# Constant transposes on TensorE in the dispatch gaps and ahead of the output projection

## What was changed

A helper `keep_running(n)` issues n transposes of the constant tile `negm` into banks 0 and 1 of PS in turn, where nobody reads them. They wait for nothing and signal nothing. 36 are put between the logits' transposes and the wait for the picks, 56 between the counts and the wait for the one-hot rows, 40 between the slot products and the first gathered tile, in both layers; 100 are put between the channel variance's sums and the waits ahead of the output projection of layer 0. That makes 2 x 132 + 100 = 364.

```diff
--- before.py
+++ after.py
@@ -1736,6 +1736,10 @@
                             ins = pe.transpose(PS[:, b, q * P:(q + 1) * P], raw[:, t * WC + pr * P:t * WC + (pr + 1) * P], ident[:])
                         ins.then_inc(xp_ready, 1)
 
+            def keep_running(n):
+                for i in range(n):
+                    pe.transpose(PS[:, i % 2, 0:P], negm[:], ident[:])
+
             def channel_sums(c):
 
                 if c == 0:
@@ -1837,6 +1841,7 @@
                     ins = pe.transpose(PS[:, 5, t * 20:(t + 1) * 20], logits_half(t // 4)[:, t % 4 * P:(t % 4 + 1) * P],
                                        ident[0:20, 0:20])
                 ins.then_inc(sem("lt_ready"), 1)
+                keep_running(36)
                 pe.wait_ge(sem("oh_ready"), l + 1)
                 counts, both = PS[:, 3, 0:(TT + 1) * NEXP], rt(*BOTH)
                 pe.matmul(counts, lstrict[:], both, start=True, stop=False, skip_group_check=True)
@@ -1846,11 +1851,13 @@
                                     both[:, t * NEXP:(t + 1) * NEXP].unsqueeze(1).to_broadcast([P, n, NEXP]), start=False,
                                     stop=t == TT - 1, skip_group_check=True)
                 ins.then_inc(sem("cnwready"), 1)
+                keep_running(56)
                 pe.wait_ge(sem("avi_in"), l + 1)
                 for q in range(NPAIR):
                     ins = pe.matmul(PS[:, 4, 0:2 * NTILE], E["boh"][:, q, :], E["avi"][:, q].rearrange("p w i -> p (w i)"),
                                     start=q == 0, stop=q == NPAIR - 1)
                 ins.then_inc(sem("slots_ready"), 1)
+                keep_running(40)
 
             def moe(l):
                 def x_job(i):
@@ -2011,6 +2018,7 @@
                     ins = pe.matmul(bank(2 + h), ones[:], C["pb0"][:, c % 2, h * 512:(h + 1) * 512], start=c == 0,
                                     stop=c == CT - 1)
                 ins.then_inc(sem("var_used"), 1)
+            keep_running(100)
             pe.wait_ge(sem("ln_lo"), CT)
             pe.wait_ge(xp_dve, JOB_LO[JOB["o", 0, TT - 1]])
             output_and_router(0, KT, lambda: pe.wait_ge(sem("ln_lo"), 2 * CT))
```

## The program it belongs to

```python
def reference(x, mem, ...):
    for l in range(DEPTH):
        h = rms_norm(x, mix_norm_g[l])
        ...
        if l < N_A_LAYERS:
            mixed = conformer_conv(glu_in, conv_w[l], conv_ln_g[l], conv_ln_b[l])
        else:
            mixed = stick_breaking_attention(q_sb, sb_k, sb_v)
        mem_out = memory_attention(q_mem, mk, mv, mem_q_norm_g[l])
        x = x + jnp.concatenate([mixed, mem_out], axis=-1) @ w_out
        x = x + hier_moe(rms_norm(x, ffn_norm_g[l]), router_g_w[l], router_g_b[l],
                         router_e_w[l], router_e_b[l], moe_w_in[l], moe_w_down[l])
    return x

def conformer_conv(u, conv_w, ln_g, ln_b):
    ...
    c = layer_norm(c, ln_g, ln_b)
    return jax.nn.silu(c)
```

## Baseline

| | us |
|---|---|
| median of 3 runs | 1417.68 |
| the profiled execution's own time | 1417.68 |
| its span in the profile | 1415.9 |
| TensorE busy with matmuls (85% of the span) | 1197.6 |
| VectorE busy (62%) | 883.5 |
| ScalarE busy (46%) | 645.7 |
| TensorE waiting before L1842 for L1266, both layers | 11.7 |
| TensorE waiting before L1851 for L1302, both layers | 18.3 |
| TensorE waiting before the first gathered tile's L1862, both layers | 12.6 |
| TensorE waiting before L1722 for L1594, layer 0 | 12.6 |

### Its profile

One profiled execution on the slowest core, in us unless ns is written; L12 is line 12 of the kernel. 1 busy time (PEld: TensorE's weight loads), 2 busy tenths in 40 slices (PEclk: granted clock), 3 DMA queues, 4 the chain that ended last, 5 costly groups with the idle time before them and its releaser, 6 DMA issues.

```text
span 1415.9 us, 20695 instructions
## 1 busy us (share of the span) xinstructions
PE 1197.6 (85%) x7833; PEld 1020.5 (72%) x7833; DVE 883.5 (62%) x1675; ACT 645.7 (46%) x1124; POOL 249.4 (18%) x195
## 2 busy tenths in 40 slices
PE   3899797877599939999929999998999993999990
PEld 2788685444399828888719999886888983888870
DVE  5679759684623375777666436544783446677765
ACT  5455353444702325666635333346662132666740
POOL 1022031010000014666300000000000001465430
PEclk9999998989899969999959999998999995999995
DMA  6389696332060338999865100000005132899958
GB/s 196 105 195 201 129 186 131 67 60 49 13 237 31 114 88 307 392 379 371 301 223 193 61 31 23 23 1 16 1 1 196 56 142 95 295 383 376 385 217 356
DMA packets 97816, 234.44 MB, mean 166 GB/s; under 512 B 25493, under 2 KB 57239, under 8 KB 87736
## 3 DMA queue, kind: packets, MB, share of 16 engines
q1 hardware_dynamic: 57656, 158.46, 31.0%
q0 software_dynamic: 25056, 59.81, 16.1%
q10 hardware_dynamic: 15008, 14.87, 3.0%
HBM read 189.04 MB, written 49.28 MB: 168 GB/s over the span
## 4 chain that ended last, share of the span: by engine, by line
PE 74%; DVE 10%; issue 5%; DMA 5%; ACT 5%; SPq 0%; DVEq 0%; ACTq 0%; POOLq 0%
PE PS L1722 8%; PE PS L1724 8%; PE PS L1723 8%; PE PS L1893 8%; PE PS L1881 4%; PE PS L1882 4%; PE PS L1883 4%; PE PS L1862 4%; PE PS L1960 3%; PE PS L1962 3%; PE PS L1961 3%; PE PS L2103 2%; PE PS L1757 2%; PE PS L1699 2%; PE PS L1944 1%
## 5 line engine op out<-in xcount | busy, mean ns | idle before, releaser
L1722 PE MATMUL PS<-whi,hth_a 128*128 128x256 f32 x768 | 225.5, 294 | 24.7 <-DVE htl_a L1594 12.6
L1724 PE MATMUL PS<-whi,htl_a 128*128 128x256 f32 x768 | 219.6, 286 | 0.0
L1723 PE MATMUL PS<-wlo,hth_a 128*128 128x256 f32 x768 | 219.3, 286 | 0.0
L591 POOL DMA_INDIRECT xg<-hn,idx x62 | 64.6, 1042 | 785.3 <-DVE idx L1310 669.3
L642 ACT ACTIVATE whi<-wraw 128x2048 fp32r<-128x2048 f32 (+1 forms) x81 | 152.4, 1884 | 83.7 <-PE PS L1724 75.1
L1104 DVE TENSOR_TENSOR wlo<-wraw,whi 128x2048 fp32r<-128x2048 f32 (+1 forms) x81 | 182.7, 2257 | 9.5 <-ACT whi L642 9.5
L1722 PEld LDWEIGHTS PS<-whi,hth_a 128*128 128x128 f32 x768 | 148.2, 193 | 27.8 <-issue 14.4
L1723 PEld LDWEIGHTS PS<-wlo,hth_a 128*128 128x128 f32 x768 | 148.6, 193 | 1.9 <-issue 1.9
L1881 PE MATMUL PS<-whi,xth 128*128 128x256 f32 x496 | 146.8, 296 | 2.9 <-ACT xth L677 2.9
L598 POOL DMA_INDIRECT ybuf<-ysb,idx x62 | 136.2, 2197 | 65.9 <-DVE ysb L1337 27.4
L1724 PEld LDWEIGHTS PS<-whi,htl_a 128*128 128x128 f32 x768 | 147.8, 192 | 0.0
(11 more groups left out here) (284 smaller groups left out, 2633.7 us busy)
## 6 DMA issues: line engine op xcount, KB each, us to landing
wraw<-in_moe_w_in SPq DMA_DIRECT2D x62, 1024.0 KB, 8.7
dn<-in_moe_w_down SPq DMA_DIRECT2D x32, 512.0 KB, 9.7
hb<-in_moe_w_down SPq DMA_DIRECT2D x30, 512.0 KB, 9.9
cv<-hb POOLq DMA_DIRECT2D x21, 512.0 KB, 4.6
X<-in_x SPq DMA_DIRECT2D x16, 512.0 KB, 7.2
hn<-hb ACTq DMA_DIRECT2D x16, 512.0 KB, 2.7
yg<-ybuf SPq DMA_DIRECT2D x8, 1024.0 KB, 11.8
cv<-pb POOLq DMA_DIRECT2D x14, 512.0 KB, 5.9
```

What stands on the lines that cost most here:

```text
L1722: pe.matmul(o, hi(k)[:, tok], whi(n)[:, ws], start=k == 0, stop=False)
L1723: pe.matmul(o, hi(k)[:, tok], wlo(n)[:, ws], start=False, stop=False)
L1724: ins = pe.matmul(o, lo(k)[:, tok], whi(n)[:, ws], start=False, stop=k == nk - 1)
```

## On the chip

Run time went down by 0.55%.

With the change the kernel takes 1408.43 us, the median of 9 runs (1406.64 to 1412.87), against 1417.68 us before (9 runs, 1413.47 to 1419.0): ratio 0.9945, 95% interval 0.9933 to 0.9957. So it is faster, by 0.3 to 0.5%. The profiled execution took 1408.17 us, span 1406.4 us.

The account below looks back on a forecast made before the run. TensorE was taken to bound these stretches, with half-clock work behind its idle gaps; 10.4 us from two dispatches plus the projection's 2.9 less 0.5 made 12.8, taken as 12, so 1405.7 us, between 1400 and 1413.

Parts of the forecast that it names:

- the way to a slower kernel: All filled gaps: transposes don't hold the clock up, run on at 0.24 us each, about 1438 us; chance of slower 0.10.
- no delay of wanted work: All filled gaps: at full clock 36, 56, 40, 100 transposes fill about 4.2, 6.6, 4.7, 11.7 us, each under its gap.
- Counts: Each layer's dispatch: counts fall from 4.1 us at half clock to about 2.1, saving 2.0 us.
- Slot products and the first gathered tile's transposes: Each layer's dispatch: slot products save 0.5 us and the first eight transposes 0.9 us by leaving half clock.
- Projection: Layer 0's output projection: half clock from 379.86 to about 385.7 goes, saving 2.9 us; some 0.5 returns as a wait.
- the first expert's products: Each layer's dispatch, after the gather: products at half clock for about 3.7 us speed up, saving 1.8 us.
- the remainders of 1 to 2.5 us in each gap: Idle time left behind each transpose group: 1 to 2.5 us, expected too short for the clock to fall.
- The sum: Both dispatches and the projection: 5.2 us per dispatch, 10.4 for two layers, with the projection 12.8 us, taken as 12.

## Afterwards

### Why the prediction was right about the direction and too large in its sum

**What the change does.** It makes the kernel faster because constant transposes keep TensorE busy while it would wait, and the work behind the waits then runs at full clock. That is shown: with the groups cut to 6, 9 and 7 transposes in each dispatch and 17 ahead of the projection, at the same places, the kernel took 1418.47 us against 1417.78 us before, ratio 1.0004 (0.9994 to 1.0013), and its clock was at 0.51 to 0.54 behind every gap; with 36, 56, 40 and 100 it took 1408.43 against 1417.68 us, and the granted clock was 1.00 at the projection's start, where it had been 0.52. The Trainium skill, in its page "TensorE: Matmul & The Clock Gate", section "What's actually happening", says that "the default state is throttled, and activity releases the throttle"; the trace agrees: behind unfilled gaps the granted clock was 0.50 (1.2 GHz) with a 128x256 matmul every 0.21 us, and in dense work 1.00 (2.4 GHz) with one every 0.12 us.

**Do transposes hold the clock up?** The prediction named this as the way to a slower kernel (1438 us). They do: 100 in a row took 11.08 us, 0.111 us each, at a granted clock of 1.00 from end to end. They also bring it back: in the dispatch of layer 0 the clock was at 0.50 after the counts and returned to 1.00 while TensorE ran nothing but the 56 transposes (from 506.95 to 514.9 us, in the kernel with the change; the granted clock is the third number from the right):

```profile
508.00:509.00 1.00, 1.00 (x7) 1.00 (x6) 0.90 (x4) 0.00 (x0) 0.00 (x0) 0.50 0.84 25
512.00:513.00 1.00, 1.00 (x11) 1.00 (x10) 0.95 (x2) 0.00 (x0) 0.00 (x0) 1.00 0.00 0
```

The Trainium skill's page "TensorE: Matmul & The Clock Gate", section "Part 4: PE-mode transpose", says that full clock "doesn't engage" for transposes, as they don't count as busy in the same way; by that the filler would not have kept the clock up. These traces show otherwise for f32 transposes of 128x128, and the measurement decides.

**Do they fit their gaps?** The prediction had 0.12 us each and no delay of wanted work. At full clock that holds, 0.111 us, and 36, 56, 40 and 100 left 1.8, 3.0, 2.1 and 1.8 us idle (the 56 in layer 1). It doesn't hold where the clock falls inside a group: 56 transposes then took 7.97 us instead of 6.3, still inside their gap of 9.3, and with the dispatches' transposes alone 40 took 7.11 instead of 4.6, just past it.

**The terms, one by one, from the profile of the change.** Counts: 2.0 us per layer forecast, 1.87 measured in both. Slot products and the first gathered tile's transposes: 1.4 forecast, 0.8 and 0.7 measured. Projection: 2.9 less 0.5 forecast, 1.7 measured. It was 2.5 ahead once before's half-clock stretch was over, lost 0.5 again at the 97th product, behind a wait for the rows that VectorE updates, as forecast, and the rest went into a slightly slower store of the normed rows (8.0 us to land instead of 7.8) that a copy waits for. Together these fall short by 2.3 us.

**The step that failed** is the first expert's products: the prediction gave them 1.8 us per layer, because it took the remainders of 1 to 2.5 us in each gap for too short for the clock to fall. In the last one, TensorE idled 2.13 us for the gather, ran eight transposes, and idled 1.46 us for ScalarE's copy (1.91 and 1.68 us in layer 1); within that the clock fell, at 524 us in layer 0 and at 1190 us in layer 1. The 24 products ran at half clock for longer than before, and the stretch from their start to the first down product took 0.3 us more in layer 0 and 1.0 us more in layer 1, instead of 1.8 less: 5.0 us of the sum's 12.8 in the two layers. With the last gap filled (56 instead of 40 transposes, and 11 between the tile's transposes and the products) the products issued every 0.12 us, and layer 1's dispatch took 38.28 us instead of 40.46. Even so a part of the term was not to be had: the third tile's rows hadn't landed, and TensorE waited 1.8 us for them. And in layer 0 of that kernel the dispatch took 40.7 us, no less than the change's 40.3: the clock fell ahead of the slot products and again in the second expert's products.

**The total agreed better than its parts.** The sum was 12.8 us, taken as 12; the kernel came out 9.25 us faster by the medians. But the touched stages hold 5.6 us of the 9.5 between the two spans, and 5.55 in a second profile of the same kernel; 5.6 us alone would have given 1412.1 us, so the total came near the forecast by a part that the sum didn't have. For the prediction that was luck. The rest lies in stages without an edit, and there the same instructions took different times in different profiles: the stick-breaking attention took 88.1 or 89.8 us and layer 1's projection 97.0 to 99.6 us, short also in the kernel with few transposes that gained nothing, and long in one that gained most. In the traces the clock falls there for shorter or longer, at other instants against the program from one profile to the next. The first fence is of before, the second of after, each with the whole attention and then the start of layer 1's projection, 5.5 and 7.2 us earlier in the second:

```profile
976.00:1066.00 90.00, 86.79 (x566) 69.97 (x567) 69.40 (x68) 59.74 (x99) 0.00 (x0) 0.98 0.02 6
1072.00:1080.00 8.00, 7.33 (x39) 7.36 (x40) 2.66 (x4) 0.00 (x0) 0.00 (x0) 0.59 0.96 358
```

```profile
970.00:1060.00 90.00, 86.33 (x576) 70.64 (x577) 70.20 (x71) 61.30 (x103) 0.00 (x0) 1.00 0.02 7
1065.00:1073.00 8.00, 7.49 (x50) 7.52 (x51) 2.76 (x4) 0.00 (x0) 0.00 (x0) 0.79 0.97 369
```

The mean granted clock of the attention is 0.98 in the one and 1.00 in the other, and that of the first 8 us of the projection is 0.59 and 0.79, with no instruction of either stage changed.

The Trainium skill's page "TensorE: Matmul & The Clock Gate", section "What's actually happening", also says that the number of matmuls one kernel runs at half clock at its start differs from run to run. Two profiles of the kernel with the change show such a difference: up to the layer norm's gap they took 365.3 and 367.0 us.

Unfilled stages vary too. Against the mean of the three profiles in which a stage was left unfilled or nearly so (projection 121.5, dispatches 43.1 and 42.1 us), the change's stages (119.4, 40.25, 40.45) gain 2.1, 2.9 and 1.7 us, 6.6 together. That lies in the interval of the first comparison by the ratio (6.1 to 9.5 us), and slightly above that of the second, on another chip (1.7 to 5.9 us; 1411.58 against 1415.01 us). So by its stages the change is worth about 6 us, half of the forecast. Whose the rest of the 9.25 us is stays open. Chance fits the stages that varied without an edit, but it isn't shown: before was profiled only once, and the time exceeded the touched stages in other kernels too, with the dispatches' transposes alone by 8.2 against 4.0 us and with the last gap filled as well by 11.5 against 7.6 us, while on the other chip the change gave 3.4 us against 5.55. No run tells whether filled gaps also shift later stages to their shorter values.

### What to carry to other kernels

Where TensorE waits for other engines and dense work follows, price the gap twice: the wait, and the half-clock stretch behind it. Filling the gap pays in full only if the clock then stays up until the dense work runs: remainders of 1.5 to 3.0 us cost it in some places here and not in others, and filling them brought layer 1's dispatch from 40.5 to 38.3 us. Look at the granted clock of each stretch in several profiles before counting a remainder as harmless. And when a gain of half a per cent is read from two profiles, cut them at the same instructions and count only the stages that were touched: here 4 of 9.5 us were elsewhere. Then profile the kernel before more than once, so that the spread of the other stages is known.

### What was unexpected of the hardware

The clock fell without any single wait being long: in the change's dispatches the waits were 2.13 and 1.46 us in layer 0 and 1.91 and 1.68 us in layer 1, with eight transposes between them. A remainder of 3.0 us at one and the same place, ahead of the slot products, made the clock fall in layer 0 of two profiles (with the dispatches' transposes alone, and with the last gap filled) and in layer 1 of neither. And a gather's first rows, which mostly let TensorE start some 7 us after the slot products, let it start only 11.3 us after them once, while the core's DMA engines were full; in the profiles where the gather was on time they were as full soon after, so what made it late is not shown. Last, f32 transposes of a constant, which nobody reads, raised the clock from 0.50 to 1.00 and held it there.
